# Joint attention: the scores of the pair two ahead move to between the second and the third group of transposes

## What was changed

For a pair with three groups, TensorE now transposes the first two groups of pair i-2, then makes the scores of pair i, then transposes the third group. Before, the scores of pair i came ahead of all three. Pairs with one or two groups keep their order, and so does everything that the other engines do. Groups and weighings come in the same order among themselves as before, so each keeps its bank.

```diff
             pairs, chunks = st["pairs"], st["chunks"]
             for i in range(len(pairs) + 6):
+                turns = pairs[i - 2]["turns"] if 0 <= i - 2 < len(pairs) else []
+                early = turns[0:2] if len(turns) == 3 else []
+                for t in early:
+                    yield "turn", t, pairs[i - 2]
                 if i < len(pairs):
                     yield "scores", pairs[i], None
-                if 0 <= i - 2 < len(pairs):
-                    for t in pairs[i - 2]["turns"]:
-                        yield "turn", t, pairs[i - 2]
+                for t in turns[len(early):]:
+                    yield "turn", t, pairs[i - 2]
                 if st["wide"]:
                     if i >= 5 and i % 2 and (i - 5) // 2 < len(chunks):
                         yield "weigh", chunks[(i - 5) // 2], None
```

## The computation

```python
def gqa_attend(q, k, v):
    s = jnp.einsum('bqkgd,bnkd->bkgqn', q, k, preferred_element_type=jnp.float32)
    p = jax.nn.softmax(s, axis=-1).astype(v.dtype)
    return jnp.einsum('bkgqn,bnkd->bqkgd', p, v)

def gqa_mixer(hl, hc, ang, w_qkv, q_g, k_g, w_o, ctx_out):
    ...
    k_all = jnp.concatenate([kc, kl], axis=1)      # 256 context keys and 512 latent keys
    v_all = jnp.concatenate([vc, vl], axis=1)
    ...
    ob = lax.map(lambda q: gqa_attend(q, k_all, v_all), qb)      # 16 heads, 4 blocks of 128 queries
    ...
        oc = gqa_attend(qc.reshape(B, C, AT_KV_HEADS, AT_GROUP, HEAD_DIM), kc, vc)   # context rows: 256 keys
```

## The kernel as it stood

| | |
|---|---|
| time, median of 3 | 3915.51 us (3909.19 to 5486.82) |
| the profiled execution | 3911.42 us, span 3909.6 us |
| busy, share of the span | PE 96%, DVE 51%, ACT 25%, POOL 15% |
| from 1000 to 1160 us, inside joint attention | PE 148.85 us, DVE 123.97, ACT 93.44 of 160; granted clock 1.00 |

### One profiled run, no edit

How to read it: one execution, slowest core, us unless ns; L and a number is a source line. 1 busy time by engine, 2 the same in 40 slices (tenths; PEclk the granted TensorE clock), 3 DMA queues, 4 the chain that set the end, 5 groups by cost and what they waited for, 6 DMA issues and landing times.

```text
span 3909.6 us, 42229 instructions
## 1 busy us (share of the span) xinstructions
PE 3761.3 (96%) x16228; PEld 2532.3 (65%) x16232; DVE 1980.2 (51%) x3455; ACT 971.4 (25%) x2243; POOL 586.8 (15%) x476
## 2 busy tenths in 40 slices
PE   9999999999999899999999899999999999999997
PEld 4458345445555555555554578888568888778886
DVE  3654446535673576555300846664765666244343
ACT  2142215521552312112201632021313111212020
POOL 1001000010000111111201511112422111111111
PEclk9999999999999999999999999999999999999999
DMA  4102331022002133323212314543102444212221
GB/s 144 65 31 88 100 120 44 1 77 86 26 1 64 65 108 108 129 95 121 69 50 81 76 44 151 180 165 108 65 22 95 164 172 151 71 65 87 86 87 43
DMA packets 226949, 342.46 MB, mean 88 GB/s; under 512 B 32256, under 2 KB 100512, under 8 KB 226720
## 3 DMA queue, kind: packets, MB, share of 16 engines
q1 hardware_dynamic: 201552, 321.65, 24.0%
q0 software_dynamic: 6816, 10.01, 1.3%
q10 hardware_dynamic: 18384, 8.11, 0.7%
HBM read 334.08 MB, written 4.06 MB: 86 GB/s over the span
## 4 chain that ended last, share of the span: by engine, by line
PE 88%; DVE 5%; ACT 2%; POOL 2%; issue 2%; DMA 0%; DVEq 0%; ACTq 0%; POOLq 0%
PE psum L1777 43%; PE psum L1527 30%; PE psum L1897 3%; PE psum L1844 3%; PE psum L1874 2%; PE psum L1633 1%; DVE small L2794 1%; DVE arena L2484 1%; ACT arena L2251 1%; POOL arena L2975 1%; PE psum L1556 1%; PE psum L1568 1%; PE psum L1585 1%; ACT arena L2239 1%; PE psum L1479 1%
## 5 line engine op out<-in xcount | busy, mean ns | idle before, releaser
L1527 PE MATMUL psum<-HC,ring 128*128 128x256 f32 (+2 forms) x3184 | 1040.2, 486 | 14.6 <-ACT HC L2170 4.5
L1527 PEld LDWEIGHTS psum<-HC,ring 128*128 128x128 f32 (+1 forms) x3184 | 602.0, 191 | 440.4 <-issue 382.7
L1777 PE MATMUL psum<-arena,ring 128*128 128x256 f32 (+1 forms) x2304 | 604.7, 416 | 5.2 <-ACT arena L2031 5.2
L1777 PEld LDWEIGHTS psum<-arena,ring 128*128 128x128 f32 x2304 | 433.5, 190 | 149.8 <-ACT arena L2031 10.0
L1777 PE MATMUL psum<-arena 128*128 128x256 f32 (+1 forms) x1792 | 472.4, 417 | 0.4
L1777 PE MATMUL psum<-HC,ring 128*128 128x256 f32 (+1 forms) x1792 | 438.5, 398 | 6.1 <-ACT arena L2031 4.4
L1777 PEld LDWEIGHTS psum<-arena 128*128 128x128 f32 x1792 | 340.4, 190 | 115.4 <-ACT arena L2036 0.7
L2932 POOL TENSOR_TENSOR ring<-ring 128x1024 f32<-128x1024 f32 (+1 forms) x80 | 217.4, 2717 | 1197.0 <-DVE arena L2319 1181.5
L1777 PEld LDWEIGHTS psum<-HC,ring 128*128 128x128 f32 x1792 | 339.5, 191 | 84.5 <-issue 9.5
L2484 DVE SCALAR_TENSOR_TENSOR arena<-ring,cond,arena 128x512 f32<-128x512 f32 x448 | 318.6, 749 | 8.0
L2388 DVE TENSOR_TENSOR arena<-psum,arena 128x384 f32<-128x384 f32 (+2 forms) x80 | 44.5, 557 | 378.4 <-PE psum L1777 378.4
(11 more groups left out here) (234 smaller groups left out, 3772.7 us busy)
## 6 DMA issues: line engine op xcount, KB each, us to landing
ring<-in_mlp_w SPq DMA_DIRECT2D x64, 2048.0 KB, 8.8
ring<-in_ada_w SPq DMA_DIRECT2D x48, 2048.0 KB, 8.0
ring<-in_na_qkv SPq DMA_DIRECT2D x6, 2048.0 KB, 7.9
ring<-in_ab_in SPq DMA_DIRECT2D x5, 2048.0 KB, 8.0
ring<-in_cd_in SPq DMA_DIRECT2D x4, 2048.0 KB, 9.8
ring<-in_pw SPq DMA_DIRECT2D x8, 1024.0 KB, 6.7
ring<-in_at_qkv SPq DMA_DIRECT2D x3, 2048.0 KB, 7.7
ring<-in_ab_out SPq DMA_DIRECT2D x2, 2048.0 KB, 7.7
```

The lines of the kernel that those rows point to most:

```text
L1527: last = nc.tensor.matmul(out, lhs, rhs, start=(k == 0), stop=(k == len(t.pairs) - 1))
L1777: last = nc.tensor.matmul(bank(at, u["T"], u["T"] * m), w[:, i, P * m:P * m + P], x[:, i, :], start=(opens and m == 0 and i == 0), stop=(i ...
```

## Forecast, written ahead of the run

TensorE bounds joint attention before the change; after it, a ring through VectorE sets the step. Plain steps add 45 us, steps with a weighing 7.5, less about 5: 48 us, taking 3911 to 3915 to about 3962 us, range 3938 to 3990.

## Timing with the edit

The kernel now needs 2.0% more time.

The changed kernel took 3986.51 us (median of 4, 3985.76 to 3994.24), the kernel before 3913.86 us. The ratio is 1.0202, 95% interval [1.0189, 1.0215]: slower by 2.0%. The medians differ by 73 us, the ratio gives 79. The ratio is taken from the fast runs alone; one of the four runs of the kernel before took 5486.82 us and raises its median by 1.7 us.

A forecast was written before the change was run, and what follows sets the result against it.

The forecast's parts named there:

- The gain is at most 11 us, from the wait of 0.34 us for ScalarE: Joint attention, TensorE: the scores now cover ScalarE's copy, removing 0.34 us per pair, at most 32 x 0.34 = 11 us.
- The ring of 6.45 us in a step without a weighing and 7.05 with one: Joint attention: scores, maxima, scaling, copy, second group, next scores take 6.45 us against 3.81; with a weighing 7.05 against 6.56.
- the sum of 48 us: Joint attention: 17 plain steps and 15 with a weighing add 45 + 7.5 us, less about 5 at the end.
- The handover from VectorE's copy to TensorE: Joint attention: between VectorE's copy and TensorE's second early group, counted as 0.1 us of the 6.45 us ring.
- the wait for the take of 0.42 us: Joint attention, steps with a weighing: the second early group waits for VectorE's 0.42 us take behind the copy; part of 7.05.
- TensorE's own durations stay as they were: Joint attention: the sum keeps the earlier kernel's TensorE times, 0.55 us for a group and 1.89 for the scores.
- the term for the clock: Joint attention: a lower TensorE clock would be needed to pass 2% slower; slower by over 2% got chance 0.10.
- The prediction's own remark that at a clock of 0.83 in this stage the time would pass 3990 us: Joint attention: at the 0.83 granted in another attention stage, busy 13.3 of 20 us, the kernel would pass 3990 us.
- 3962 us, 3938 to 3990, within 2% at 0.89: Whole kernel: expected time and range; chances 0.01 faster by over 2%, 0.89 within 2%, 0.10 slower by over 2%.
- the 3911 to 3915 us from which the prediction counted: Whole kernel before the change: the base time to which the prediction added 48 us.

## Afterwards

### Why the prediction named the right mechanism and gave too short a time

The main cause of the measured 2.0% is a ring between TensorE and VectorE that the new order closes. TensorE's next scores now stand behind two groups of transposes. These need probabilities that VectorE scales only after the maxima of the scores just made, and a bank that VectorE empties after that. In the changed kernel the first of the two groups waits 2.06 us for the scaling and the second up to 0.76 us for the copy, in every step without a weighing; before, the only wait was 0.34 us. With three extra matmuls of constants put into the longer wait, so that TensorE's clock stayed at 1.00, the kernel still took 3963.4 us, 53 us more than the kernel before. That is the ring alone. The other 23 us, up to the changed kernel's 3986.5, are the clock; by the traces of the stage they are 28.5.

Point by point:

- **The gain is at most 11 us, from the wait of 0.34 us for ScalarE.** That wait did vanish, and the count was right, but no run showed its gain in full. With VectorE's scaling moved ahead of the maxima, where a step with a weighing no longer waited for VectorE's copy, such a step took 6.39 us against 6.56: 0.17, not 0.34. With one early group only, the 0.34 us came back ahead of the weighing.
- **The ring of 6.45 us in a step without a weighing and 7.05 with one.** Right, and close in size. With the extra matmuls, at full clock, the steps took 6.51 and 6.94 us, and the sum of 48 us stands against 53 measured. The handover from VectorE's copy to TensorE took 0.15 us rather than the 0.1 assumed, and in the step with a weighing both groups ran on behind the copy (1.06 us together), so that the wait for the take of 0.42 us, a part of the 7.05, did not come. The ring was read from the kernel before alone: how long after the scores VectorE's last work of the step ended (3.9 us), plus one group (0.55) and the scores (1.89). Moving the scaling ahead of the maxima on VectorE took 52 us off the changed kernel (3933.9), although in the kernel before the same edit was worth nothing (ratio 1.0002). So the place of the scaling, behind the maxima and ahead of the copy, is part of the ring: it delays the probabilities and the bank alike. Each of the two holds a step by itself. With the probabilities in time, a step without a weighing still took 5.06 us because of the bank; with only one early group, which never waits for that bank, it took 5.13 because of the probabilities (3934.4 us, 24 more than before). In the kernel before it took 3.81.
- **TensorE's own durations stay as they were.** This is the step that failed: the term for the clock was left out of the sum and kept only as an unlikely way to pass 2%, at a chance of 0.10. The prediction worked out that TensorE would idle for more than 2 us in every second step, and had a row of this very kernel where a stage with 13.3 us of work in 20 was granted 0.83. It should have carried the one into the other. In the changed kernel the mean granted clock from 1000 to 1230 us was 0.82, the scores took up to 3.37 us in place of 1.89, and two steps took 15.17 us on average (ten rounds, 1065.99 to 1217.72) in place of 13.45. That is 1.72 us x 16 = 28 us by the rows and 23 us by the two runs. With it the sum would have been 48 + 23 to 28, or 3982 to 3991 us from the same base. The prediction's own remark that at a clock of 0.83 in this stage the time would pass 3990 us was thus nearly the measured case; what was wrong is that it was held to be unlikely.
- **3962 us, 3938 to 3990, within 2% at 0.89.** Too low by about 25 us. The ratio of 1.0202, applied to the 3911 to 3915 us from which the prediction counted, gives 3990 to 3994 us, at the upper end of the range or past it.

Why did the clock fall here and hardly at all in the kernels with the scaling moved ahead or with one early group, where the step without a weighing grew by 1.3 us and not by 2.7? The rows show the pattern, not a rule. In the changed kernel two waits, 2.06 and 0.76 us, lie close together with 0.66 us of work between them, and the 3 us that hold them had 0.68 us of TensorE's work; the granted clock then stood at 0.50 for the next 6 us. With only one wait of 1.58 or 1.61 us, the clock dipped now and then (means of 0.97 from 1000 to 1230 us for both kernels). What the runs do not tell apart is the length of the waits and the kind of work between them: in a step without a weighing TensorE did nothing but transposes from the end of the scores to the next scores, for 4.6 to 5.1 us in the changed kernel and 3.2 in the other two. The Trainium skill, "TensorE: Matmul & The Clock Gate", section "What's actually happening", tells of two levels, 1.2 and 2.4 GHz, that depend on how busy the array has been; the rows agree, 0.50 and 1.00 standing for the two; values between, such as 0.87, are means over a window. Its section "HAM oscillation — how this bites in real kernels" tells of a loop whose every round starts cold after a wait for a DMA of about 3 to 5 us; the trace agrees in the pattern, with scores of 3.37, 3.27 and 3.37 us behind the waits in three successive rounds, but here the waits were for VectorE, and no single one in these rounds was longer than 2.06 us.

What was not tried: taking the copy for the third group out of the ring as well, by another order of VectorE or another bank. Whether the new order of TensorE would then gain anything of its 11 us stays open.

### What to carry to other kernels

Before moving work up in an in-order engine's program, ask for each thing it needs at which point of the *other* engine's program it is made, and whether that point now lies behind something that the moved work holds up. If so, the step is at least as long as that loop, however idle the other engine is: VectorE was busy for 124 of 160 us in the kernel before and for 121 of 230 in the changed one, and still set the pace. And when a sum says that TensorE will idle in every round, price its work behind those gaps at the lower clock too, from a stretch of the same kernel that has such gaps.

### What the runs showed of the hardware that was not expected

Added matmuls can make a kernel faster. 2.74 us of matmuls without use in each step without a weighing, put where TensorE waited, took the kernel from 3986.5 to 3963.4 us, because the granted clock rose from a mean of 0.82 to 1.00 in that stage. And the clock fell and rose again within one round of two steps (15.2 us): it was 0.50 from 1065 to 1071 us, 0.99 in the next 3 us and 1.00 from 1074 to 1080. The mean over the round from 1065.99 to 1081.17 was 0.83, which by the two levels puts about a third of its time at the lower one (an estimate); a mean over a stage hides that.
